# Coarser pieces of dense matrix work between the steps of a recurrent scan, and the decay and rate part of its preparation one round earlier

## The chip, the cores and the metric

One Trainium2 chip, all 8 cores, one launch. Each core runs the same program on its own share: one of the 8 prompts (2048 tokens of width 1024) and 16 of the 128 sample sequences (8 tokens each). No data passes between the cores. The time is the device time of the slowest core, in microseconds (us); the number to compare is the median of several runs.

## What is computed

One layer of a decoder with three branches that read the same normalized input. Cut to what matters:

```python
xn = rmsnorm(x)
proj = xn @ w_in                       # 1024 x 13440
h, b_gate, c_gate, g_conv, p_shift, g_rwkv, q_mem, g_mem, m_conv, m_rwkv, m_mem = split(proj)
y_conv = b_gate * conv3(c_gate * h) * silu(g_conv)
y_mem  = softmax(q_mem @ K_mem.T / 16) @ V_mem * silu(g_mem)       # 4 heads, 256 memory rows
# RWKV-7: 16 heads of 64; r, k, v from p_shift mixed with the token before
decay = exp(-exp(-softplus(-(w0 + tanh(wd) @ w_up)) - 0.5)); a = sigmoid(a0 + ad @ a_up)
for t:   # S is 64 x 64 for each head
    S = S * decay - (S @ kk) outer (kk * a) + v outer k ;  o = S @ r
y_rwkv = (groupnorm(o) + bonus) * silu(g_rwkv)
merged = sum_i sigmoid(m_i) * (y_i @ w_branch[i]);  y = rmsnorm(x + merged @ w_out)
```

## The kernel before, in words

The prompt is cut into 4 panels of 512 tokens. The scan goes in 72 rounds (`UNITS`), each for one pair of heads (128 rows) and 256 tokens, in chunks of 64 tokens; panel 2 has 8 more rounds for the sample sequences. A round has a head, where TensorE transposes four operands and multiplies them into the chunk matrices (`scan_head`, 0.0), six stages that invert the chunks' triangular matrices by repeated squaring (`stage_at(k)`, 3.4 + 1.25k, each with one step for head 0 and one 0.6 later for head 1), and a chain of four chunks (`chain_at(c)`, 11.8 + 1.8c) that carries the state: U is computed from the state M0, copied by VectorE (`("u", c)`), multiplied back (`("M", c)`), and added to the state by VectorE (`("m0", c)`, or `("mt", G)` and a scaling). The next round's first transposes wait for that last addition (`dve_sc`, "end").

Beside the scan of unit g each engine carries the preparation of unit g+1 (`prep`, its times are counted from the start of the round before its own) and the finishing of unit g-1 (`post`). The preparation computes decay and rate from two small matmuls (`wd`, `wa` in PSUM bank 2), two tanh on ScalarE (`tw`, `ta`), a scaling on GpSimd (`sg`), a cumulative sum on VectorE (`("S")`), two exp on ScalarE (`E`, `Ei`), and then r, k (matmul part `rk`, 16 matmuls of 256 columns) and v, gate (`vg`, 16 more) into the same bank 2. `rk` waits for `ta`, since it overwrites what `ta` reads.

All other matrix work is called dense: projections of the convolution and memory branches (`cv`, `mm`), the attention of the sample (`sa`), the merge with its gates (`mg`, `mgS`) and the output (`out`), as keys of mostly 8 matmuls of 512 columns, into PSUM banks 0 and 1 in turn. A key may start when the key two before it has been read.

Nothing is scheduled at run time. `Plan` deals the pieces of the dense keys in order to the places of `OPEN`; each program (`pe_program`, `act_program`, `dve_program`, `pool_program`, `sp_program`) merges its streams by the numbers that they yield (`in_order`), and this gives one fixed order for each engine. The numbers are units of plan, 20 in a round, not microseconds. In real time an engine takes its instructions in that order and each waits for its semaphores. The merge of a panel may start only 38 units after the start of the panel's last round, and the merge of the last panel follows the last round. So some rounds have no dense work, and behind the last round there is a stretch of dense work alone.

ScalarE's functions here need two tables: `ln` has one, `tanh` the other, and each change is an ACT_TABLE_LOAD just ahead of the function, behind the same wait.

## Time and profile before

| what | value |
|---|---|
| median of 3 runs | 2750.03 us (2749.15 to 2822.44) |
| profiled execution, its own time | 2765.62 us |
| its span on the slowest core, 7 | 2764.5 us (all cores: 2726.4 to 2764.5 us) |
| TensorE (PE) busy | 2249.5 us, 81% |
| VectorE (DVE) busy | 1444.6 us, 52% |
| ScalarE (ACT) busy | 1231.5 us, 45% |
| GpSimd (POOL) busy | 845.9 us, 31% |
| granted TensorE clock, mean | 0.837 on core 7, 0.863 on core 1 |

The profile is of one execution. Its time is 15.6 us over the median of the runs, and 1.1 us over its own span. PE is the engine of the matmuls and PEld that of its weight loads, which run beside them. A duration stands in the row, and in brackets the idle time of the engine before it and what ended it. In the rows of stretches, behind a stretch and its length stand each engine's busy us with its instructions, the granted clock, and the DMA engines' share and GB/s.

### The profile page before, as it was taken

The page shows a single profiled execution, that of the slowest core. Times are in us where ns is not written, and L with a number is a line of the kernel's source. Part 1 is how long each engine was busy: PE and PEld are TensorE (multiplying, and loading weights), DVE is VectorE, ACT ScalarE, POOL GpSimd, SP SyncE. Part 2 cuts the span into 40 slices and gives each one's busy share as a digit, 9 for nine tenths or more (in the row PEclk, how much of TensorE's full clock was granted, in tenths as well). Part 3 has the DMA queues.
Part 4 walks back from the last instruction along what each step waited for, and adds up shares of the span by engine and source line. Part 5 has one row for each costly group of instructions (what it writes and reads, how often), then busy time and mean ns, then how long its engine had stood idle before and what let it go on. Part 6 is the DMA issues. An engine that isn't in the chain of part 4 may idle for free.

```text
span 2764.5 us, 56059 instructions; the slowest of 8 cores (2726.4 to 2764.5 us)
## 1 busy us (share of the span) xinstructions
PE 2249.5 (81%) x21611; PEld 1205.9 (44%) x21611; DVE 1444.6 (52%) x3534; ACT 1231.5 (45%) x3109; POOL 845.9 (31%) x1534
## 2 busy tenths in 40 slices
PE   3788788776899888788888878766679998888898
PEld 2454444554444534334445333344434445434344
DVE  2555555444555556555555665654545444555532
ACT  3344444554554445444444444444445444444311
POOL 1332333332333232333333333322123332223221
PEclk9998998565899879989999888956579888888787
DMA  6356323761354353333554534411123333433474
GB/s 138 62 101 128 63 55 67 116 102 24 56 92 77 58 128 61 54 62 62 115 90 72 123 62 76 69 18 30 32 54 62 62 62 62 97 65 63 68 149 97
DMA packets 94829, 209.80 MB, mean 76 GB/s; under 512 B 40521, under 2 KB 42722, under 8 KB 94534
## 3 DMA queue, kind: packets, MB, share of 16 engines
q0 software_dynamic: 49744, 165.96, 36.0%
q1 hardware_dynamic: 44822, 40.26, 5.2%
q8 instruction: 175, 2.87, 0.4%
q14 instruction: 88, 0.72, 0.1%
HBM read 356.30 MB, written 15.82 MB: 135 GB/s over the span
## 4 chain that ended last, share of the span: by engine, by line
PE 58%; ACT 15%; DVE 15%; issue 7%; DMA 2%; POOL 2%; DVEq 0%; ACTq 0%; SPq 0%; POOLq 0%
PE ps L185 54%; PE ps L188 4%; ACT L191 3%; DVE s_dense L208 2%; ACT s_XZY L194 2%; DMA s_R<-cv 2%; DVE s_XZY L205 2%; ACT s_dense L191 2%; ACT s_mb L191 1%; DVE s_dense L217 1%; ACT s_w L191 1%; DVE s_M L201 1%; DVE s_xt L208 1%; ACT s_ta L191 1%; ACT s_rn L191 1%
## 5 line engine op out<-in xcount | busy, mean ns | idle before, releaser
L185 PE MATMUL ps<-s_xnT,s_ring 128*128 128x512 bf16 (+1 forms) x4384 | 1034.8, 369 | 85.5 <-ACT s_ta L191 59.2
L185 PEld LDWEIGHTS ps<-s_xnT,s_ring 128*128 128x128 bf16 x4384 | 387.5, 105 | 369.9 <-issue 158.4
L194 ACT CAST s_XZY<-ps 128x256 bf16<-128x256 f32 (+2 forms) x816 | 272.5, 338 | 336.2 <-PE ps L185 333.2
L224 POOL DMA_DIRECT2D s_ring<-wall x284 | 163.9, 579 | 719.2 <-PE ps L185 690.6
L185 PE MATMUL ps<-s_XZY 64*64 64x64 bf16 (+1 forms) x4704 | 216.1, 214 | 141.2 <-DVE s_XZY L205 122.6
L185 PEld LDWEIGHTS ps<-s_XZY 64*64 64x64 bf16 x4704 | 141.4, 113 | 312.3 <-DVE s_XZY L205 242.3
L191 ACT ACT_TABLE_LOAD x153 | 196.3, 1283 | 144.9 <-PE ps L185 122.0
L205 DVE TENSOR_TENSOR s_XZY<-ps,s_XZY 128x128 bf16<-128x128 f32 (+1 forms) x672 | 184.4, 283 | 142.4 <-ACT s_XZY L194 134.0
L191 ACT ACTIVATE s_dense<-ps 128x512 f32<-128x512 f32 (+1 forms) x208 | 121.0, 584 | 280.0 <-PE ps L185 279.2
L208 DVE SCALAR_TENSOR_TENSOR s_dense<-s_dense,ps 128x512 f32<-128x512 f32 (+2 forms) x176 | 116.7, 663 | 232.2 <-PE ps L185 138.6
L191 ACT ACTIVATE s_Mst<-s_Mtmp,s_EB 128x64 f32<-128x64 f32 x128 | 44.4, 347 | 208.4 <-DVE s_Mtmp L205 208.3
L208 DVE SCALAR_TENSOR_TENSOR s_r<-ps,s_omu,s_mb 128x256 f32<-128x256 f32 x64 | 31.0, 484 | 190.7 <-ACT s_mb L191 161.3
L205 POOL TENSOR_TENSOR s_yR<-s_ot,s_gs 128x256 bf16<-128x256 f32 x64 | 46.2, 722 | 248.3 <-DVE s_ot L208 248.2
L185 PE MATMUL ps<-s_U,s_tok 64*64 64x64 bf16 (+1 forms) x512 | 60.5, 233 | 69.9 <-DVE s_U L214 69.3
L194 ACT COPY s_tok<-ps 128x1024 bf16<-128x1024 bf16 (+1 forms) x72 | 69.4, 963 | 106.7 <-PE ps L188 106.7
L185 PE MATMUL ps<-s_M,s_WT 128*64 128x128 bf16 x256 | 68.7, 269 | 55.6 <-DVE s_M L205 24.5
L214 DVE CAST s_U<-ps 64x128 bf16<-64x128 f32 x272 | 76.1, 282 | 70.2 <-PE ps L185 66.6
L185 PEld LDWEIGHTS ps<-s_U,s_tok 64*64 64x64 bf16 (+1 forms) x512 | 29.7, 113 | 169.6 <-DVE s_U L214 111.0
L205 DVE TENSOR_TENSOR s_SBK<-ps,s_m 128x512 bf16<-128x512 f32 x128 | 82.7, 683 | 37.5 <-PE ps L185 37.4
L191 ACT ACTIVATE s_mb<-ps,s_vecs 128x256 f32<-128x256 f32 x192 | 92.9, 485 | 8.3 <-PE ps L185 4.9
L205 DVE TENSOR_TENSOR s_M<-ps,s_Mst 64x64 bf16<-64x64 f32 x256 | 56.5, 221 | 76.4 <-PE ps L185 72.9
L205 POOL TENSOR_TENSOR s_dense<-s_dense 128x512 f32<-128x512 f32 (+2 forms) x72 | 74.4, 1034 | 57.3 <-DVE s_dense L208 56.4
(245 smaller groups left out, 4363.6 us busy)
## 6 DMA issues: line engine op xcount, KB each, us to landing
s_ring<-wall POOLq DMA_DIRECT2D x284, 512.0 KB, 5.8
s_xt<-xall SPq DMA_DIRECT2D x34, 512.0 KB, 8.6
y<-s_xt SPq DMA_DIRECT2D x17, 512.0 KB, 3.3
s_R<-ck POOLq DMA_DIRECT2D x16, 512.0 KB, 6.2
s_R<-cv POOLq DMA_DIRECT2D x16, 512.0 KB, 6.5
s_R<-swkv SPq DMA_DIRECT2D x16, 256.0 KB, 5.0
wkvs<-s_R SPq DMA_DIRECT2D x16, 256.0 KB, 4.4
s_xt<-mem SPq DMA_DIRECT2D x2, 512.0 KB, 14.7
```

Of the source, the lines that this page charges most:

```text
L185: return self.put(self.e.matmul(out, lhsT, rhs, start=start, stop=stop))
L188: return self.put(self.e.transpose(out, in_, ident))
L191: return self.put(self.e.activation(out=out, in_=in_, func=func, **kw))
L194: return self.put(self.e.copy(out=out, in_=in_))
L201: return self.put(self.e.tensor_scalar(out=out, in0=in0, scalar1=s1, scalar2=None, op0=op0))
L205: return self.put(self.e.tensor_tensor(out=out, in0=in0, in1=in1, op=op))
L208: return self.put(self.e.scalar_tensor_tensor(out=out, in0=in0, scalar=s, in1=in1, op0=op0, op1=op1))
L214: return self.put(self.e.tensor_copy(out=out, in_=in_))
L217: return self.put(self.e.reciprocal(out=out, in_=in_))
L224: return self.e.dma_start(out=out, in_=in_)
```

## The change

The places of a round go from 30 to 16, and a piece from two matmuls to four: one place ahead of the stages, one behind each stage, one ahead of the chain and two in each chunk of the chain. Keys that had one piece of two matmuls (`s`, `den`, `o`) keep one, and the three pieces of a `mgS` key stay three. The pieces of the sample's attention, of the transposes and of the norms go from two to one. In the preparation, `wd`, `wa`, `tw`, `ta`, `sg` and `S` move into the preceding round, beside its last two chunks; `E` and `Ei` move from the stages to the start of the round; `rk` is issued in one run right behind the round's first matmuls, and `vg` in four parts, one between the two heads of each of the stages 1 to 4.

```diff
-OPEN = sorted([0.8, 1.2, 1.5] + [stage_at(k) + 0.95 for k in range(6)] + [3.2, 11.0, 11.15, 11.3, 11.6]
-        + [chain_at(c) + z for c in range(4) for z in (0.25, 0.45, 0.95, 1.3)])
+OPEN = ([3.2] + [stage_at(k) + 0.95 for k in range(6)] + [11.2]
+        + [chain_at(c) + z for c in range(4) for z in (0.3, 1.2)])
...
     z = T_END + 0.8
     while True:
         yield z
-        z += 0.45
+        z += 0.9
...
     def conv(self, p, j, xs="HCGB"):
         for x in xs:
-            self.main(("cv", p, j, x), 4)
+            self.main(("cv", p, j, x), 2)
 
     def mem(self, p, h, xs):
         for x in xs.split():
-            self.main(("mm", p, h, x), 4 if x[0] in "qg" else 1)
+            self.main(("mm", p, h, x), 2 if x[0] in "qg" else 1)
...
                 for x in "gb":
-                    self.main(("mg", p, ct, i, x), 4)
+                    self.main(("mg", p, ct, i, x), 2)
             if p == PS:
                 for x in "gb":
                     self.main(("mgS", ct, x), 3)
...
             for hf in range(2):
-                self.main(("out", pp, li, hf), 4)
+                self.main(("out", pp, li, hf), 2)
...
         for kc in range(8):
-            if kc % 2 == 0 and kc > 0:
-                yield z[kc // 2]
+            if kc == 4:
+                yield z[1]
             ins = mm(o[:, :], wt[:, kc, 128 * (a % 2):128 * (a % 2) + 128], K.xnT[p % 2][:, kc, :], kc == 0, kc == 7)
...
# pe_program, prep
-        yield 0.7
+        yield -3.8
         E.wait_ge(S["act_lora"], ("wd", "S" if u.sample else u.p))
...
-        yield 0.85
+        yield -3.6
         E.wait_ge(S["pe_pr"], (g, "wd"))
         mm(P[:, 256:256 + n], K.loraW[64:128, j * 128:(j + 1) * 128], wd[64:128, c0:c0 + n]).then_inc(S["pe_pr"].up((g, "wa")), 1)
...
-                yield ((1.75, 2.15, 2.45, 2.9), (6.2, 6.8, 7.45, 8.05))[part][q]
+                yield ((0.9, 1.0, 1.1, 1.2), (5.0, 6.2, 7.45, 8.7))[part][q]
...
# act_program, prep
-        yield 1.2
+        yield -3.4
         E.wait_ge(S["pe_pr"], (g, "wa"))
...
-        yield 1.6
+        yield -3.0
         if g >= 1:
-            E.wait_ge(S["dve_pr"], (g - 1, "T"))
+            E.wait_ge(S["dve_pr"], (g - 1, "B"))
             E.wait_ge(S["pool_pr"], (g - 1, "t7"))
...
# E and Ei: from 4.6 and 5.1 to 0.05 and 0.1, with the same waits; mv and tg: from 8.75 and 9.35 to 9.15 and 9.7
# dve_program, prep: S from 2.85 to -2.2, v and gs from 9.5 and 10.05 to 9.9 and 10.5
-        yield 2.85
+        yield -2.2
         E.wait_ge(S["pool_pr"], (g, "sg"))
...
# pool_program, prep
-        yield 1.9
+        yield -2.8
         E.wait_ge(S["act_pr"], (g, "tw"))
         ts(K.w[:, N], K.w[:, N], 0.5, ALU.mult, 0.5, ALU.add).then_inc(up((g, "sg")), 1)
-        yield 3.1
+        yield 1.2
...
-        yield 3.5
+        yield 1.6
         E.wait_ge(S["act_pr"], (g, "ta"))
         E.wait_ge(S["dve_pr"], (g, "S"))
```

## Rows read from the trace of the kernel before

**Rows 1.** Head of the page: span, each engine's busy time, the clock in tenths.
```profile
span 2764.5 us, 56059 instructions; the slowest of 8 cores (2726.4 to 2764.5 us)
PE 2249.5 (81%) x21611; PEld 1205.9 (44%) x21611; DVE 1444.6 (52%) x3534; ACT 1231.5 (45%) x3109; POOL 845.9 (31%) x1534
PEclk9998998565899879989999888956579888888787
```

**Rows 2.** Stretches by kind of round: busy us of PE, PEld, DVE, ACT, POOL.
```profile
81.30:466.60 385.30, 312.37 (x3216) 175.32 (x3215) 213.03 (x529) 175.25 (x443) 123.97 (x238) 0.90 0.41 77
937.40:1245.30 307.90, 250.50 (x2311) 123.54 (x2309) 180.38 (x419) 144.98 (x365) 95.11 (x180) 0.90 0.41 76
...
1781.30:2034.70 253.40, 170.98 (x1938) 105.48 (x1938) 133.60 (x354) 113.67 (x316) 64.66 (x128) 0.61 0.17 28
709.30:903.10 193.80, 177.03 (x1693) 86.99 (x1692) 101.25 (x268) 97.43 (x240) 67.20 (x120) 0.97 0.44 76
...
2066.20:2304.60 238.40, 219.36 (x2227) 117.46 (x2227) 119.43 (x315) 113.83 (x290) 77.74 (x137) 0.87 0.33 61
2567.00:2764.50 197.50, 179.56 (x901) 83.14 (x900) 70.42 (x118) 42.78 (x83) 51.46 (x69) 0.79 0.55 105
```

**Rows 3.** Waits of the whole span: total us, times, longest us.
```profile
PE ps L185 <- DVE s_XZY L205: 133.2, 181, 3.1
PE ps L185 <- ACT s_ta L191: 69.6, 56, 2.4
PE ps L185 <- DVE s_U L214: 69.3, 63, 3.9
...
PE ps L185 <- ACT s_XZY L194: 16.9, 49, 0.9
```

**Rows 4.** VectorE's own waits, whole span.
```profile
DVE s_r L208 <- ACT s_mb L191: 161.3, 54, 6.4
```

**Rows 5.** Timeline, a merge round's chain: before it, its last chunk, the next transpose.
```profile
890.15 0.26 PE L185 MATMUL ps<-s_XZY,s_tok 64*64 64x64 bf16 x8
...
900.35 0.48 DVE L208 SCALAR_TENSOR_TENSOR s_ot<-s_ot,s_hv,s_v 128x256 f32<-128x256 f32 x1
...
900.92 0.71 POOL L205 TENSOR_TENSOR s_yR<-s_ot,s_gs 128x256 bf16<-128x256 f32 x1 [1.12 <-DVE s_ot L208]
...
902.21 0.22 DVE L205 TENSOR_TENSOR s_Mtmp<-ps,s_Mst 128x64 f32<-128x64 f32 x1 [1.05 <-PE ps L185]
...
903.12 0.22 PE L188 MATMUL ps<-s_identb,s_AR 128*128 128x128 bf16 x1
```

**Rows 6.** Timeline, rounds without dense work: one's chain, the next one's head.
```profile
1881.02 0.26 PE L185 MATMUL ps<-s_XZY,s_tok 64*64 64x64 bf16 x8 [0.48 <-DVE s_XZY L205]
...
1889.94 0.29 PE L188 MATMUL ps<-s_identb,s_AR 128*128 128x128 bf16 x1 [0.68 <-DVE s_M L201]
...
1891.49 0.63 PE L185 MATMUL ps<-s_wdadS,s_loraW 64*128 64x128 bf16 x2
...
1892.26 1.28 ACT L191 ACT_TABLE_LOAD   x1 [0.23 <-PE ps L185]
1893.55 0.37 ACT L191 ACTIVATE s_w<-ps,s_hv 128x128 f32<-128x128 f32 x1
...
1894.01 0.30 POOL L202 TENSOR_SCALAR s_w<-s_w 128x128 f32<-128x128 f32 x1 [3.14 <-ACT s_w L191]
1894.23 1.03 PE L185 MATMUL ps<-s_xnS,s_ring 128*128 128x128 bf16 x8 [2.11 <-ACT s_ta L191]
...
1894.41 0.57 DVE L211 TENSOR_TENSOR_SCAN s_s<-s_maskS,s_w 128x128 f32<-128x128 bf16 x1 [1.51 <-POOL s_w L202]
```

**Rows 7.** Timeline, head of a body round: two small matmuls of the preparation and dense work between.
```profile
1127.40 0.28 PE L185 MATMUL ps<-s_wdad,s_loraW 64*128 64x256 bf16 x1
...
1128.15 0.28 PE L185 MATMUL ps<-s_wdad,s_loraW 64*128 64x256 bf16 x1
```

**Rows 8.** Tiles of the preparation and the table loads: ns min/median/max.
```profile
L191 ACT ACT_TABLE_LOAD  x153: 1283/1283/1283, 21.0 to 2746.4; - x153
...
L211 DVE TENSOR_TENSOR_SCAN s_s<-s_maskP,s_w x64: 675/840/931, 54.2 to 2533.7; 128x256 f32<-128x256 bf16 x64
```

More of the change, by code:

```diff
@@ L283, in open_places @@
     for u in UNITS:
-        for z in OPEN + ([19.6, 20.6, 21.4, 22.2, 23.0] if u.sample else []):
+        for z in OPEN + ([19.6, 20.8, 22.2] if u.sample else []):
             yield u.at + z
@@ L356, in head @@
             self.ln[key] = -220.0 + 8.0 * li
-            self.at[key] = [self.ln[key] + 2.0, self.ln[key] + 2.5]
+            self.at[key] = [self.ln[key] + 2.0]
             self.xuse.append(key)
@@ L361, in head @@
         key = ("nrm", "S", 0)
-        self.ln[key], self.at[key], self.xload[key] = -140.0, [-130.0, -129.5], -218.0
+        self.ln[key], self.at[key], self.xload[key] = -140.0, [-130.0], -218.0
         self.xuse.append(key)
         self.place(key)
-        self.at["lora", 0] = [-150.0, -149.5, -149.0, -148.5]
+        self.at["lora", 0] = [-150.0, -149.5]
         self.place(("lora", 0))
@@ L386, in main @@
                     break
-                self.put(q, 2)
+                self.put(q, 1)
             elif q[0] == "lora":
@@ L390, in main @@
                     break
-                self.put(q, 4)
+                self.put(q, 2)
             self.side.pop(0)
@@ L420, in attention @@
         if b < NB:
-            self.main(("sa", b, "k0"), 2)
-            self.main(("sa", b, "k1"), 2)
+            self.main(("sa", b, "k0"), 1)
+            self.main(("sa", b, "k1"), 1)
         if b > 0:
-            self.main(("sa", b - 1, "do"), 2)
+            self.main(("sa", b - 1, "do"), 1)
         if b < NB:
-            self.main(("sa", b, "s"), 2)
+            self.main(("sa", b, "s"), 1)
     def merge(self, p):
@@ L462, in body @@
             self.conv(0, j)
-            self.main(("cv", "S", j, "A"), 4)
+            self.main(("cv", "S", j, "A"), 2)
         for q in range(8):
             if q < 4:
-                self.main(("kt", q), 4)
-            self.main(("nat", q), 4)
+                self.main(("kt", q), 2)
+            self.main(("nat", q), 2)
         self.norms([("nrm", 1, li) for li in range(4)])
@@ L503, in rounds @@
             z = (UNITS[u.g - 1].at if u.g else -20.0)
[L504 to L505 removed]
+            self.use(("rk", u.p, u.j), z + 0.9, z + 1.3)
+            self.use(("vg", u.p, u.j), z + 4.9, z + 8.8)
     def wall(self, w):
@@ L622, in mem_kt @@
             for kc in range(8):
-                if kc % 4 == 0 and a + kc > 0:
-                    yield z[2 * a + kc // 4]
+                if kc == 0 and a == 1:
+                    yield z[1]
                 ins = mm(o[:, a * 256:a * 256 + 256], wt[:, kc, a * 128:a * 128 + 128], K.memnT[:, kc, :], kc == 0, kc == 7)
@@ L636, in mem_nat @@
             for kc in range(8):
-                if kc % 4 == 0 and mt + kc > 0:
-                    yield z[2 * mt + kc // 4]
+                if kc == 0 and mt == 1:
+                    yield z[1]
                 ins = mm(o[:, mt * 256:mt * 256 + 256], K.memnT[:, kc, mt * 128:mt * 128 + 128], wt[:, kc, :], kc == 0, kc == 7)
@@ L650, in conv @@
         for kc in range(8):
-            if kc % 2 == 0 and kc > 0:
-                yield z[kc // 2]
+            if kc == 4:
+                yield z[1]
             ins = mm(o[:, :], wt[:, kc, 128 * (a % 2):128 * (a % 2) + 128], K.xnT[p % 2][:, kc, :], kc == 0, kc == 7)
@@ L663, in conv_sample @@
         for a in range(4):
-            if a > 0:
-                yield z[a]
+            if a == 2:
+                yield z[1]
             wt = weights(("cv", 0, j, a // 2))
@@ L680, in mem @@
             for kc in range(8):
-                if kc % 2 == 0 and kc > 0:
-                    yield z[kc // 2]
+                if kc == 4:
+                    yield z[1]
                 ins = mm(o[:, :], wt[:, kc, dc * 128:dc * 128 + 128], K.xnT[p % 2][:, kc, :], kc == 0, kc == 7)
@@ L707, in mem_sample @@
         for a in range(4):
-            if a > 0:
-                yield z[a]
+            if a == 2:
+                yield z[1]
             wt = weights(("mm", 0, h, a // 2))
@@ L769, in merge @@
         for kc in range(8):
-            if kc % 2 == 0 and kc > 0:
-                yield z[kc // 2]
+            if kc == 4:
+                yield z[1]
             ins = mm(o[:, :], wt[:, kc, c:c + 128], src[:, kc, :], kc == 0, kc == 7)
@@ L804, in out @@
             for kc in range(8):
-                if kc % 4 == 0 and a + kc > 0:
-                    yield z[2 * a + kc // 4]
+                if kc == 0 and a == 1:
+                    yield z[1]
                 ins = mm(o[:, a * 256:a * 256 + 256], src[:, kc, li * 128:li * 128 + 128], wt[:, kc, :], kc == 0, kc == 7)
@@ L1336, in shift_part @@
             ins.then_inc(up((g, nm)), 1)
-        yield 3.4
-        E.wait_ge(S["pe_pr"], (g, "rk"))
-        E.wait_ge(S["pool_pr"], (g, "car"))
-        if u.sample and j > 0:
-            E.wait_ge(S["dve_pr"], (g - 3, "v"))
-        elif not u.sample and K.before[g] is not None:
-            E.wait_ge(S["dve_pr"], (K.before[g], "v"))
-        shift_part(0, "mr")
-        yield 4.05
-        shift_part(1, "mk")
-        yield 4.6
+        yield 0.05
         E.wait_ge(S["dve_pr"], (g, "S"))
@@ L1362, in prep @@
         act(eo, src, AF.Exp, scale=-C0).then_inc(up((g, "E")), 1)
-        yield 5.1
+        yield 0.1
         E.wait_ge(S["act_pr"], (g, "E"))
         act(K.s[:, N], K.s[:, N], AF.Exp, scale=C0, bias=K.lnhalf[:, 0:1]).then_inc(up((g, "Ei")), 1)
+        yield 3.4
+        E.wait_ge(S["pe_pr"], (g, "rk"))
+        E.wait_ge(S["pool_pr"], (g, "car"))
+        if u.sample and j > 0:
+            E.wait_ge(S["dve_pr"], (g - 3, "v"))
+        elif not u.sample and K.before[g] is not None:
+            E.wait_ge(S["dve_pr"], (K.before[g], "v"))
+        shift_part(0, "mr")
+        yield 4.05
+        shift_part(1, "mk")
         yield 5.7
@@ L1375, in prep @@
             S["act_pr"].mark((g, "raw"))
-        yield 9.35
+        yield 9.7
         if g >= 3:
@@ L1780, in prep @@
         mix(2, vt, "v")
-        yield 10.05
+        yield 10.5
         gs = K.gs[g % 3][:, N]
```

20 lines of the change are left out of this document (5 added, 15 removed).

## The prediction, made before the changed kernel ran

> **What bounds the kernel now.** I read the head of the page first: TensorE is busy 81% of the span, no other engine over 52%, and the clock digits fall to 5 and 6 in two places [rows 1]. So TensorE is near the bound, but about 515 us of its span are idle (2764.5 less 2249.5). The stretches by kind of round then show that this idle time is uneven [rows 2]. Counting the rounds by their first transposes, 709 to 903 us holds 6 rounds of merge work with 60 dense matmuls each: 32.3 us a round, TensorE 91% busy. 81 to 467 and 937 to 1245 us hold 18 rounds of convolution and memory work ("body" rounds below): 38.5 us a round, 81% busy, 7.2 us idle. 1781 to 2034 us holds 9 rounds with next to no dense work: 28.2 us a round, 67% busy, 9.2 us idle. So 60 dense matmuls of about 0.22 us cost a merge round only some 4 us over an empty one: there they lie in the waits of the scan. Empty rounds are bound by the latency of the scan, merge rounds nearly by TensorE, body rounds by neither alone. The waits say where TensorE stands still [rows 3]: for the stages (VectorE's additions and ScalarE's copies of XZY) 150.1 us, for the tanh of the rate 69.6 us, for the copies of U 69.3 us.
>
> **Part 1, the preparation's decay and rate leave the head.** Removed is TensorE's wait for `ta` ahead of `rk`, 69.6 us in 56 places [rows 3]. The timeline of an empty round shows its make [rows 6]: the small matmuls, a table load of 1.28 us, `tw`, `ta`, and 2.11 us of idle TensorE. After, `rk` follows the round's first matmuls at once; what is late next is the step `y`, which needs VectorE's masked product, and the 16 matmuls of `rk` stand over that. I count -69.6.
>
> The moved work comes back at the end of the round, and this is the disputed price. In VectorE's queue `S` now stands between the copy of U of the last chunk and the addition of the state, for which the next round's transposes wait. `S` waits for `sg` on GpSimd, `sg` for `tw` on ScalarE, and in ScalarE's queue the table load goes with `tw` wherever no dense tanh has come first. From the start of `wd` to the start of `S` an empty round shows 2.92 us [rows 6]; `S` itself takes 0.84 [rows 8]; so 3.8 us behind `wd`. `wd` goes out at the end of the third chunk, and the state's addition of the fourth is due about one chunk later: from the step ahead of the chain to the next transposes a merge round takes 12.97 us, 3.2 a chunk, and an empty one 8.92, 2.2 a chunk [rows 5, 6]. So where the load comes with it the addition is late by 0.6 us in a full round and by 1.6 in an empty one, some 2.0 with the pair of small matmuls ahead of it. Without the load the chain to `S` is 1.3 shorter and would fit, but `sg` is also queued on GpSimd behind the branch product yR of the unit finished last: in a merge round that ends at 901.63, `sg` (0.4) then ends at 902.03, `S` would run until about 902.9, and the addition now stands at 902.21 [rows 5]. That is 0.7 late, and for it wait the scaling of M0 and the transposes at 903.12. I take 2.0 (with a little less where the fill of the last chunk covers it: 1.7) for 17 rounds with empty or attention work, 29 us, and 0.5 for the other 55, 27 us: +56. The ends are 0 (all of it covered) and 2.0 in all 72 rounds, 144.
>
> The two small matmuls lose the dense pair that stood between them, and the second waits for the first. Starts 0.75 us apart with the dense pair between [rows 7]; without it I take 0.5 for a pair that was free: 0.3 us lost a round, half of it covered by waits of the chain, +11 (0 to 22).
>
> A rule on the table. In the rows a load takes 1283 ns, always [rows 8], and `tw` starts 0.01 us behind it; ahead of the load ScalarE was only waiting for TensorE [rows 6]. The Trainium skill (ScalarE: Activation LUTs, What ACT_TABLE_LOAD costs) puts a switch at 1283 ns of load and some 1380 ns of drain, 2.66 us in all. By that figure each of the loads ahead of `tw` (28 in the rounds before, of which [rows 6] has one) would cost 1.38 us more at the end of its round, an estimate of 39 us, and the total would be 39 us higher. The row agrees with the load and shows no drain beside it, so the sum goes by the row.
>
> **Part 2, E and Ei to the start, rk in one run, vg one part a stage.** VectorE's queue stands still 161.3 us ahead of the mix of r, for ScalarE's copies mb [rows 4], and the additions of the stages are queued behind that mix; the copies come late since `rk` does and since GpSimd's carry copies stand behind `sg` and the identities of the stages. All three come earlier after, and ScalarE loses two exp of 0.45 and 0.51 us from the first stages. Also each of the stages 1 to 4 gets four `vg` matmuls (0.43 us) between its heads, where before two stages had eight and two had none. So of the 150.1 us of waits in the stages I take half as gone, -75. Ends: 0, and -133 (the whole of the VectorE line).
>
> **Part 3, the grid.** Per round the stages have 28 dense matmuls instead of 18, the chain 32 instead of 34, the head 4 instead of 8. The work is the same; a stage's fill doubles to some 0.9 us, under which ScalarE's copy and VectorE's addition lie. That is in part 2's half. What changes besides is the number of rounds that the work fills. A round holds 16 times 4 = 64 matmuls instead of 60, so a merge takes 6.0 rounds instead of 6.4. But pieces that stay whole now take a larger share of a round: panel 2's merge with its 48 `mgS` pieces goes from 240 places in 30 (8.0 rounds) to 144 in 16 (9.0). It starts at plan time 1166, 15.3 rounds before the scan's end (1472); with the output (1.3) and a pad of 0.4 for a load there remain 5.6 rounds for panel 3's body before, 4.65 after, so that 45 of its 212 places are left over before (90 matmuls), and 41 of 116 after (150). So about 60 matmuls move behind the scan. There the row gives 197.5 us [rows 2], of which some 28 are the last round's scan (as an empty round); the rest is for 534 matmuls of 512 columns and 128 of 256, so 0.28 for one of 512: +17; in the rounds they are worth 0.22 each at most, -13. Together +4 (-13 to +17).
>
> **The sum.** -69.6 + 56 + 11 - 75 + 4 = -73.6. Against the profile's own 2765.6 that gives 2692; against the median of the runs, 2750.0, it gives 2676, a change of 2.7%. A measurement of this kernel tells about 2% from no change, so 2695 and 2805 are the limits.
>
> **Rivals.** *The wait only moves.* The place is VectorE's queue between the last copy of U and the last addition of the state; the price is 2.0 us in each round, 144 us. For it: `S` now hangs on three engines in a row, GpSimd's queue has products of about 1 us and waits for weights ahead of `sg`, and TensorE, with only four matmuls to do there, runs out. Against it: in merge and body rounds dense tanh brings the table back before `tw` in more than half, and a body round is 6 us longer than a merge round, so its chunks are longer too. It decides when `sg` comes more than about 2.5 us behind `wd` in nearly all rounds. With the stages giving only 25 back: -69.6 + 144 + 11 - 25 + 4 = +64, 2815.
>
> *Little comes through.* Body rounds are held by VectorE (59% busy in the second stretch) and by bank changes, not by the head; a key of two places is still read by the same queue. Then part 2 gives 25 only, and the sum is -69.6 + 56 + 11 - 25 + 4 = -24: 2726.
>
> *The clock comes with it.* The granted clock was 0.97 in the merge stretch at 91% busy, 0.90 in the body stretches at 81%, and 0.61 in the empty one at 67% [rows 2]; but 0.87 at 92% in the second merge, so it doesn't only rise. If the waits go and the clock in the 30 body rounds (1155 us at 38.5, 81% of it TensorE) rises from 0.90 to 0.97, their busy time falls by up to 7%, 65 us: 2611. The Trainium skill (TensorE: Matmul & The Clock Gate, What's actually happening) has the slow clock as the default and activity as what releases it; the rows agree in the empty stretch, where the clock is nearer the 1.2 than the 2.4 GHz.
>
> *The change doesn't do what it says*: the number of segments of dense work among the scan's small matmuls stays about the same (21 and 22 a round by the order of the numbers), so nothing is saved by fewer switches; I give that nothing.
>
> **How the numbers follow.** The forecast, 2676, has 0.45; the clock's 2611 has 0.10; little, 2726, has 0.25; the moved wait, 2815, has 0.20. The range goes from 2615 to 2800: it leaves out half of the clock's case and two thirds of the moved wait's. Faster by over 2%: 0.10 and 0.42 of the forecast's, 0.52. Slower by over 2%: 0.12 of the moved wait's. Within: 0.36.
>
> **What would show it.** TensorE's wait for `s_ta` gone from its list. `ACT_TABLE_LOAD` ahead of `s_w` behind the third chunk, and VectorE's wait of `s_s` for GpSimd's `s_w` (79.3 us in 59 places now, all of it free) ahead of the last `s_Mtmp` or `s_M`; if the transposes then wait over 100 us for `s_M`, the moved wait is right. The mix of r without its 161 us, and stage waits near 75 us. Empty rounds near 26.5 us, merge rounds near 31, body rounds near 37; more than 200 us behind the scan. The prediction is wrong if body rounds don't shorten, or if TensorE's waits for U grow by more than the head gives.

## The result and the profile after

| | before | after |
|---|---|---|
| median on the same chip | 2753.92 us (4 runs) | 2809.89 us (2800.91 to 2841.62, 4 runs) |
| ratio after to before | | 1.020, 95% interval 1.016 to 1.024 |
| span of the profiled execution | 2764.5 us, core 7 | 2810.2 us, core 6 |
| TensorE busy | 2249.5 us | 2213.7 us |

The changed kernel is 2.0% slower, forecast was 2.7% faster. The interval is clear of no change, but not of 2%. In some runs the cores of one die had a lower granted clock and took some per cent longer; the ratios leave these runs out, the medians don't. The head of its page answers to [rows 1]. 222 of its matmul records are missing, so its busy time is slightly low; the records of its weight loads (PEld), one for each matmul, are complete:

```profile
span 2810.2 us, 55843 instructions; the slowest of 8 cores (2787.1 to 2810.2 us)
PE 2213.7 (79%) x21389; PEld 1223.4 (44%) x21611; DVE 1430.0 (51%) x3534; ACT 1254.7 (45%) x3109; POOL 829.7 (30%) x1534
...
PEclk8897788766798887888999998876558899887999
```

The stretches by kind of round, for the same rounds as in [rows 2] and in the same order (body of panels 0 and 1; empty; merge; second merge; behind the last round's start):

```profile
82.70:500.90 418.20, 326.93 (x3183) 183.88 (x3217) 210.57 (x528) 181.26 (x445) 119.06 (x237) 0.83 0.38 71
998.50:1312.90 314.40, 248.76 (x2214) 123.02 (x2250) 178.87 (x417) 145.77 (x360) 95.92 (x181) 0.83 0.41 74
1866.90:2105.20 238.30, 166.37 (x1930) 106.07 (x1930) 128.04 (x352) 114.07 (x315) 60.55 (x126) 0.61 0.16 28
739.60:959.40 219.80, 189.98 (x1684) 92.24 (x1714) 104.96 (x271) 99.08 (x241) 69.22 (x124) 0.88 0.41 71
2137.30:2358.70 221.40, 196.59 (x2121) 111.81 (x2147) 115.63 (x311) 113.42 (x287) 71.96 (x131) 0.93 0.32 58
2619.40:2810.20 190.80, 162.70 (x947) 80.70 (x962) 73.27 (x125) 47.45 (x91) 55.38 (x77) 0.97 0.64 119
```

Where there is no dense work the forecast held: nine empty rounds went from 253.4 to 238.3 us, 26.5 a round, as forecast. Where there is, it went the other way. The 18 body rounds took 693.2 us and now take 732.6, the six merge rounds 193.8 and now 219.8, and in both the clock is lower (0.90 to 0.83, 0.97 to 0.88). Cores differ in clock. The merge stretch shows it most: a round of it took 36.6 us on core 6, the one shown, and 35.2 to 35.3 on the seven others. And the last stretch before, 197.5 us on core 7 in [rows 2], took 174 us on cores 0 to 5. So the kinds are best compared on one core. This table is worked out from core 0 of each profile, with a round counted from its first transposes to the next one's (mean us of a round; the last column is the total behind the start of the last round):

| kernel | body, 30 rounds | empty, 13 | merge of panels 0 and 1, 12 | behind the last start |
|---|---|---|---|---|
| before | 38.99 | 28.21 | 32.06 | 174.1 |
| after | 40.41 | 26.56 | 34.46 | 190.8 |

Split at the first step of the stages and at the step that makes WT, the body round is head 7.21, stages 12.52, chain 19.25 us before, and 4.93, 15.05, 20.43 after; the merge round 6.39, 10.66, 15.01 and 4.59, 12.34, 17.53. So the head gives about 2 us a round, as the loss of its dense work and of the wait for `ta` should; stages and chain take more than that back. The stages also hold ten more dense matmuls than before (28 for 18). TensorE's own waits over the whole span, against [rows 3]:

```profile
PE ps L185 <- DVE s_U L214: 104.2, 85, 4.9
PE ps L185 <- DVE s_XZY L205: 92.8, 134, 3.3
PE ps L185 <- DVE s_k L208: 53.7, 55, 5.4
...
PE ps L185 <- DVE s_M L201: 34.1, 40, 2.8
...
PE ps L188 <- DVE s_M L201: 29.3, 22, 2.7
PE ps L185 <- ACT s_WT L194: 28.3, 69, 1.2
```

The last two lines were these before:

```profile
PE ps L185 <- ACT s_WT L194: 9.3, 20, 1.0
...
PE ps L188 <- DVE s_M L201: 5.0, 7, 1.4
```

`s_ta` is gone but for one wait of 1.9 us, and XZY fell by 40 us. In their place stand U (69.3 before), a wait for `s_k` that the prediction never named, and the wait of the next round's transposes (L188) for the state, 29.3 where it was 5.0. On VectorE, the wait of [rows 4] is still there:

```profile
DVE s_r L208 <- ACT s_mb L191: 172.3, 53, 5.5
...
DVE s_s L211 <- POOL s_w L202: 47.1, 35, 2.0
```

One chunk of a merge round shows the rest. This is the timeline of the changed kernel on core 6, from the first chunk to the next round's transposes:

```profile
867.93 1.03 PE L185 MATMUL ps<-s_xnT,s_ring 128*128 128x512 bf16 x4
...
868.89 0.22 PE L185 MATMUL ps<-s_U,s_tok 64*64 64x64 bf16 x2
...
869.05 0.60 ACT L191 ACTIVATE s_dense<-ps 128x512 f32<-128x512 f32 x1 [1.73 <-PE ps L185]
...
869.67 1.28 ACT L191 ACT_TABLE_LOAD   x1
...
870.96 0.38 ACT L191 ACTIVATE s_rn<-ps 128x256 f32<-128x256 f32 x1
...
871.45 0.42 DVE L208 SCALAR_TENSOR_TENSOR s_v<-ps,s_v 128x256 f32<-128x256 f32 x1 [1.85 <-ACT s_rn L191]
...
872.51 0.29 DVE L214 CAST s_U<-ps 64x128 bf16<-64x128 f32 x1
...
872.85 0.22 PE L185 MATMUL ps<-s_U,s_tok 128*64 128x64 bf16 x2 [1.00 <-DVE s_U L214]
...
875.83 1.89 PE L185 MATMUL ps<-s_xnT,s_ring 128*128 128x512 bf16 x4
...
884.21 0.69 DVE L211 TENSOR_TENSOR_SCAN s_s<-s_maskP,s_w 128x256 f32<-128x256 bf16 x1
...
884.81 0.20 DVE L205 TENSOR_TENSOR s_Mtmp<-ps,s_Mst 128x64 f32<-128x64 f32 x1
```

Read it from the top. A gate key ends in chunk 0 (867.93); its tanh on ScalarE waits 1.73 us for it; only behind that tanh comes the table load for the two `ln`; VectorE waits 1.85 us for them, and in its queue the copy of U of chunk 1 stands behind. TensorE stands idle for 1.00 us until U is there, and the four dense matmuls that took 1.03 us at 867.93 take 1.89 at 875.83: 0.26 us each became 0.47. The granted clock was 1.00 from 867.0 to 872.8 us and 0.50, the lower of the two levels, from 875.8 to 877.8. At the end of the round `S` (884.21) runs just ahead of the state's addition, as foreseen.

### The profile page after: what moved, and what is told of

Its sections match the earlier page's. It is cut to its first block, busy times and chain, and to the rows that moved or that the text cites. A ratio compares the mean times of both kernels' runs of the same rounds, so it can differ in the third digit from the quotient of the medians.

```text
span 2810.2 us, 55843 instructions; the slowest of 8 cores (2787.1 to 2810.2 us)
## 1 busy us (share of the span) xinstructions
PE 2213.7 (79%) x21389; PEld 1223.4 (44%) x21611; DVE 1430.0 (51%) x3534; ACT 1254.7 (45%) x3109; POOL 829.7 (30%) x1534
## 4 chain that ended last, share of the span: by engine, by line
PE 54%; DVE 18%; ACT 12%; issue 8%; DMA 4%; POOL 3%; DVEq 0%; ACTq 0%; SPq 0%; POOLq 0%
PE ps L185 50%; PE ps L188 4%; ACT L191 3%; DVE s_dense L208 3%; DMA s_R<-cv 2%; ACT s_dense L191 1%; DVE s_dense L217 1%; DVE s_M L201 1%; ACT s_XZY L194 1%; ACT s_mb L191 1%; DVE s_XZY L205 1%; ACT s_rn L191 1%; DVE s_xt L208 1%; POOL s_dense L202 1%; DVE s_U L214 1%
## 5 line engine op out<-in xcount | busy, mean ns | idle before, releaser
L185 PE MATMUL ps<-s_xnT,s_ring 128*128 128x256 bf16 (+1 forms) x4225 | 972.3, 369 | 97.8 <-DVE s_k L208 52.2
L185 PEld LDWEIGHTS ps<-s_xnT,s_ring 128*128 128x128 bf16 x4384 | 407.4, 106 | 371.3 <-issue 110.2
L194 ACT CAST s_XZY<-ps 128x256 bf16<-128x256 f32 (+2 forms) x816 | 268.9, 333 | 401.7 <-PE ps L185 398.3
L191 ACT ACT_TABLE_LOAD x153 | 196.3, 1283 | 197.5 <-PE ps L185 173.5
L191 ACT ACTIVATE s_dense<-ps 128x512 f32<-128x512 f32 (+1 forms) x208 | 120.6, 582 | 246.6 <-PE ps L185 240.9
L185 PE MATMUL ps<-s_M,s_WT 128*64 128x128 bf16 x256 | 69.6, 272 | 75.0 <-DVE s_M L201 34.1
L208 DVE SCALAR_TENSOR_TENSOR s_r<-ps,s_omu,s_mb 128x256 f32<-128x256 f32 x64 | 30.9, 484 | 189.1 <-ACT s_mb L191 172.3
L191 ACT ACTIVATE s_mb<-ps,s_vecs 128x256 f32<-128x256 f32 x192 | 93.7, 489 | 28.7 <-PE ps L185 28.3
L205 POOL TENSOR_TENSOR s_w<-s_w,s_k 128x256 f32<-128x256 f32 (+1 forms) x72 | 49.9, 694 | 145.4 <-DVE s_k L208 144.8
```

What stands on the lines that cost most here:

```text
L185: return self.put(self.e.matmul(out, lhsT, rhs, start=start, stop=stop))
L191: return self.put(self.e.activation(out=out, in_=in_, func=func, **kw))
L194: return self.put(self.e.copy(out=out, in_=in_))
L205: return self.put(self.e.tensor_tensor(out=out, in0=in0, in1=in1, op=op))
L208: return self.put(self.e.scalar_tensor_tensor(out=out, in0=in0, scalar=s, in1=in1, op0=op0, op1=op1))
```

## The experiments

All ratios are to the kernel before on the same chip, with 95% intervals; 1% is 27.5 us. "Preparation" is the part of the diff in the four `prep` streams, "grid" the rest. Where two ratios are compared below, the difference carries the widths of both intervals.

**The two parts alone.** In the first expectations, theory G puts the loss on the grid, theory D on the preparation's work at the round's end, theory P on its later v and gate and the wait for k.

```diff
# e1_grid: before, with OPEN, the keys' piece counts and the yields inside keys as changed; prep as before
# e2_prep: before, with all four prep streams as changed; OPEN and pieces as before
```

> The kernel before with the grid alone: 16 places, pieces of four matmuls, the preparation as it was. Theory D (the moved decay part holds the end of the round): the grid is worth nothing or a little, 2730 to 2755 us. Theory G (the coarser grid itself makes stages and chain longer, 2.4 and 1.4 to 3.3 us a round): 2800 to 2850 us, since the head gives nothing back here. Theory P (the later v, gate and the k wait of the preparation): 2740 to 2765.

> The kernel before with the whole preparation part of the change, old grid of 30 places. Theory D: most of the loss is here, 2790 to 2830 us. Theory G: the head's gain comes through, 2690 to 2730 us. Theory P: as D, 2780 to 2820, but then the waits for k and for late gates grow and not those for M.

The grid alone: 2926.88 us, ratio 1.064 (1.061 to 1.066), slower than any theory had it. The preparation alone: 2688.64 us, ratio 0.978 (0.975 to 0.980), just below the range of theory G. The grid is the loss. Its waits, with the old preparation:

```profile
PE ps L185 <- DVE s_XZY L205: 150.5, 204, 4.8
PE ps L185 <- ACT s_ta L191: 113.8, 72, 3.7
PE ps L185 <- DVE s_U L214: 104.5, 85, 4.9
```

With only four dense matmuls left in the head little covers `ta`: 69.6 became 113.8. With the preparation moved this part of the price falls away, and 4.2% of the 6.4% remain. Core 0 of `e2_prep` and of the changed kernel shows where: of 114 us between them, 57 lie in the 30 body rounds, 41 in the 12 merge rounds, 10 in four rounds with the sample's attention and 13 behind the last round's start; the rest gave 7 back.

**Parts of the preparation.**

```diff
# e3_decay: before, with only wd, wa, tw, ta, sg and S moved
# e4_s_home: the changed kernel, with
-        yield -2.2   # S
+        yield 0.02
-        yield 0.05   # E, and Ei from 0.1 to 0.65
+        yield 0.6
```

> The kernel before with the decay and rate part alone moved (wd, wa, tw, ta, sg, S); E, Ei, rk, vg, v, gate and the grid as before. Theory D: the price without the gain of an early rk except the wait for ta: 2750 to 2800 us. Theory G: TensorE's wait for ta (70 us) goes and little comes back, 2700 to 2730. Theory P: 2700 to 2730, with e2 far slower than this one.

> The changed kernel with the cumulative sum S at the start of the next round instead of ahead of the last state addition in VectorE's queue (0.02 instead of -2.2), E and Ei behind it at 0.6 and 0.65, behind the copy of the transposes. Theory D: 50 to 100 us come back, 2710 to 2760. Theory G and theory P: 2795 to 2815, as the changed kernel.

`e3_decay` came to 2707.61 us (2669.91 to 2768.62), ratio 0.975 (0.966 to 0.984): the preparation's net gain is that of the part that leaves the head, and E, Ei, `rk` and `vg` together gave nothing that can be told from zero. That nothing is made of two halves, as TensorE's waits show, first in `e3_decay`, then in `e2_prep`:

```profile
PE ps L185 <- DVE s_XZY L205: 137.4, 189, 3.1
```

```profile
PE ps L185 <- DVE s_XZY L205: 68.5, 94, 2.8
PE ps L185 <- DVE s_k L208: 56.7, 63, 4.2
...
PE ps L185 <- DVE s_SBK L205: 28.8, 34, 3.4
```

With E, Ei, `rk` and `vg` moved as well, the stages' wait for XZY halves; the wait for k (1.6 us in `e3_decay`) and that for the masked product SBK (10.4) take as much.

`e4_s_home` came to 2769.68 us, 1.007 (1.005 to 1.009), between the ranges of the theories, so `S` at the end of the round costs 1.3%, 35 us (18 to 53). The same edit on the old grid, later:

> The preparation as changed and the old grid of 30 places (the faster of the two parts, 0.978 of before), with VectorE's cumulative sum S put back behind the first steps of the next round and E and Ei behind it. In the changed kernel this edit gave 40 us. Theory (S at the end of a round delays the addition of the state, whatever the grid): 25 to 45 us again, ratio to before 0.962 to 0.969. Rival (on the old grid eight dense matmuls in the head and more places in the chain already cover it): within 8 us of the preparation alone, 0.975 to 0.981.

2668.29 us, 0.969 (0.967 to 0.971): 24 us there (12 to 37). The transposes' wait for the state (L188, `s_M`) went with it, from 22.5 us in `e2_prep` to less than 6.

**Positions against sharing.** The next kernels keep the preparation as changed and have pieces of two matmuls.

```diff
# pairs: the 16 new places, each doubled (and so the three extra ones of the sample rounds)
+OPEN = sorted([3.2, 3.21] + [stage_at(k) + z for k in range(6) for z in (0.95, 0.96)] + [11.2, 11.21]
+        + [chain_at(c) + z for c in range(4) for z in (0.3, 0.31, 1.2, 1.21)])
# pairs_stage: head and stages as pairs, the old 16 places in the chain
# pairs_chain: the old places in head and stages, the chain as pairs
# pairs_small: pairs, and
-            self.main(("mm", p, h, x), 4 if x[0] in "qg" else 1)
+            self.main(("mm", p, h, x), 4 if x[0] in "qg" else 2)
# pairs_mgs: pairs, and the three pieces of a mgS key take 6 half places instead of 3
```

> The preparation as changed, the dense work in pieces of two matmuls as before, but at the places of the new grid: each of its 16 places is two places 0.01 apart, 32 in a round, so a place still offers four matmuls while a key that needs only two fills half of it. Theory places (where the dense matmuls lie in a round costs the time: 28 in the stages, none between the two heads, four at two points of each chunk): as slow as the changed kernel, 2790 to 2820, a ratio to before of 1.01 to 1.03. Theory pieces (pieces of four that cannot be divided cost it, by half-used places of the small keys and by keys that start later): close to the preparation alone, 2680 to 2710, ratio 0.975 to 0.985.

> As the run with pairs at the new places, but the chain has its old 16 places (0.25, 0.45, 0.95, 1.3 in each chunk); head and stages are as in the changed kernel (four matmuls behind each stage and none at 0.8 to 1.5). 32 places. Theory chain (two clumps of four in a chunk are set wrongly against the steps for U and M, and this costs the time): the loss goes, ratio to before 0.975 to 0.985. Theory stages (28 dense matmuls in the stages, where a stage then lasts longer than its additions need, and the head without any): the loss stays, ratio 1.01 to 1.02. Half each would give about 1.0.

> The counterpart: head and stages have their old places (three at 0.8 to 1.5, one behind each stage, the four about 11), the chain has the new ones (0.3 and 1.2 of each chunk, doubled, so clumps of four). 30 places. Theory chain: the loss stays, ratio to before 1.01 to 1.02, and the chain segment of a body round takes 20.4 us or more. Theory stages: the loss goes, ratio 0.975 to 0.985. If neither this run nor its counterpart loses, the two act only together, through the clock.

`pairs` 2720.09 us, 0.986 (0.978 to 0.993); `pairs_stage` 2711.95, 0.983 (0.975 to 0.990); `pairs_chain` 2687.04, 0.976 (0.967 to 0.985). The clumps of four in the chain cost nothing that shows; the positions in head and stages perhaps 0.7%, inside the intervals. Neither theory of position holds for the loss, and `pairs` lies between its own two: at the very same places, 3.4% (2.2 to 4.6) hang on how keys share them.

> The run with pairs at the new places came out at 0.986 of before where the changed kernel, with the same places, is at 1.020. Left between them is how the keys share the places: with pairs the second half of a place goes to the next key, in the changed kernel a key that has only one short piece (s, den, o of the memory branch, and each of the three pieces of mgS) holds a whole place. Here only the memory branch's short keys take both halves of a place again, everything else is as with pairs. Theory half-filled places: the body rounds of before's kind take 40.4 us instead of 38.9 and there is more work left in the attention rounds; 60 to 70 us of the 90 come back, a ratio to before of 1.007 to 1.015. Rival (pieces of four cost by themselves, whoever shares): no change from 0.986.

> As the run with pairs at the new places, but each piece of a mgS key holds both halves of its place, so the merge with the sample's outputs goes from 7.5 to 9 rounds and ends later. Theory half-filled places: work of panel 3 moves behind the scan, 616 dense matmuls there become about 660 to 690, and the stretch behind the last round's start goes from 166.5 us to 180 to 190; the rounds of that merge get cheaper by 0.5 us each at most; the total 10 to 20 us slower than with pairs, ratio 0.989 to 0.993. Rival: the work that moves out of these rounds makes them as much shorter, no change.

`pairs_small` 2795.77 us, 1.016 (1.014 to 1.018); `pairs_mgs` 2739.96, 0.996 (0.995 to 0.998), each a little slower than expected. When the memory branch's short keys take whole places, 3.0% are lost (2.1 to 4.0), and when mgS does, 1.1% (0.2 to 2.0). The stretches of the first ten rounds and of rounds 24 to 31, first of `pairs` (core 3), then of `pairs_small` (core 1):

```profile
82.80:483.50 400.70, 325.18 (x3344) 186.15 (x3343) 210.47 (x532) 187.43 (x452) 123.64 (x244) 0.86 0.44 81
957.50:1262.30 304.80, 243.86 (x2248) 120.83 (x2249) 180.00 (x417) 145.97 (x360) 96.10 (x181) 0.87 0.42 76
```

```profile
81.90:493.10 411.20, 331.75 (x3219) 183.45 (x3217) 211.29 (x528) 180.90 (x445) 119.16 (x237) 0.83 0.39 73
983.30:1294.70 311.40, 253.50 (x2249) 122.45 (x2249) 179.16 (x417) 145.44 (x360) 95.33 (x181) 0.82 0.41 75
```

The second pair holds 125 fewer matmuls in its first line and takes 10.5 us longer; with the same 2248 in its second line, 6.6 us longer, at a clock 0.05 lower. On core 0 the body rounds are 38.89 and 40.47 us, the latter as in the changed kernel (40.41). Core 0 is the fastest of `pairs`: its seven others take 39.3 to 39.5 us, where the changed kernel takes 40.5 to 40.8 there. Sharing wins back about 1.3 us a body round, 39 us in the 30.

**Is it the hole itself?** A short key of two matmuls leaves half of its place empty, a hole. Two edits of the changed kernel:

```diff
# after_ride: a short key of the memory branch takes no place, it follows the key before
+                self.at[key] = [self.end(self.order[-1]) + 0.02]
+                self.place(key)
# after_twice: its two matmuls are issued twice, the second time over the first (one of the loops)
-            for mt in range(2):
+            for mt in (0, 1, 0, 1):
```

> The changed kernel with its pieces of four and its 16 places, but the short keys of the memory branch (two matmuls each, 80 keys) take no place of their own: each follows the last piece of the key before it, so that such a place holds six matmuls. Theory half-filled places: the body rounds come back to about 38.9 us and the attention rounds to 35, ratio to before 0.985 to 0.995 (what is left of the loss is mgS). Rival (pieces of four that aren't divided are what costs): 1.01 to 1.02.

> The changed kernel, with the two matmuls of each short key of the memory branch issued twice into the same bank, the second time over the first: the result is the same, the half-filled places are full, and TensorE has 160 matmuls of 512 columns more. Theory waits (the half-empty place leaves the scan's waits without cover, and that time passes anyway): 160 matmuls for nothing, within 8 us of the changed kernel, ratio to before 1.015 to 1.024. Theory clock (the idle halves keep the clock down): faster than the changed kernel by 10 us or more. Rival (the rounds are bound by TensorE's work, not by waits): 160 times 0.25, 40 us slower, 1.034.

`after_ride` 2812.16 us, 1.016 (1.014 to 1.018); `after_twice` 2809.48, 1.021 (1.019 to 1.023). The second came out as expected: 160 more matmuls for nothing, so the time in those holes passes anyway. The first did not, it fell in its rival's range: without any hole the kernel is nearly as slow. On core 0 its body rounds take 41.27 us, the stages 15.94 of them, where places now hold six matmuls; its attention rounds got faster (35.8 us against 40.0). So filling the holes costs nothing, and taking them away in this form gains nothing in the body rounds. What `pairs` has and both others lack is that a short piece makes the next key start at the middle of a place; whether it's the even clumps of four or the changing alignment that helps the body rounds stays open.

**A place for WT.**

```diff
# fill_wt: the changed kernel, with the place ahead of the chain behind the step that makes WT
-OPEN = ([3.2] + [stage_at(k) + 0.95 for k in range(6)] + [11.2]
+OPEN = ([3.2] + [stage_at(k) + 0.95 for k in range(6)] + [11.6]
```

> The changed kernel with its one place ahead of the chain moved from 11.2 to 11.6, behind the step that makes WT, so that four dense matmuls cover VectorE's copy of WT. Theory cover: TensorE's wait for s_WT (28 us in 66 places in the changed kernel, 9 in 20 before) falls to 10, and the time by 15 to 20 us, 2790. Theory clump: the wait only moves to the step ahead of the place (s_XZY or s_M), nothing changes beyond 5 us.

2839.27 us, 1.032 (1.023 to 1.042), on the slower side of both theories, though the interval touches that of the changed kernel. The wait for `s_WT` (ScalarE's copy, L194) did fall, from 28.3 to 16.3 us, and XZY rose from 92.8 to 120.6.

```profile
PE ps L185 <- DVE s_XZY L205: 120.6, 142, 3.3
...
PE ps L185 <- ACT s_WT L194: 16.3, 32, 1.0
```

**Alignment in the merges.** A merge round took 34.46 us in the changed kernel, 34.16 in `pairs` and 31.07 in `e2_prep` and `pairs_chain`. It holds somewhat more on the new grid: 98.7 matmuls with streamed weights against 93.7 in `e2_prep` (weight loads on core 0). With 16 places and keys of two, a round has room for exactly eight keys, so each round has its keys' ends at the same places: every round is aligned alike. The next kernel keeps the 98.7 and moves only the ends.

```diff
# after_phase: the changed kernel, the merges of panels 0 and 1 start one place later
         while self.z < ready:
             self.z = next(self.places)
+        if p < 2:
+            self.z = next(self.places)
# after_ln: the changed kernel, the two ln and the two exp behind them ahead of that tanh
-        yield 12.5   # and 12.52, 13.0, 13.02 to 12.14, 12.16, 12.18
+        yield 12.12
```

> The changed kernel, but the merges of panels 0 and 1 start one place later, so that in their 12 full rounds the key that ended at the first place of chunk 0 (its tanh ahead of the ln on ScalarE) now ends at the second, its tanh behind them. Nothing else moves. Theory alignment (a tanh that waits for TensorE ahead of the ln makes the copy of U in chunk 1 late, the same way in each round, and the clock falls after it): the wait for U of 1.26 us a round goes, merge rounds go from 34.5 us to 32 to 33, 15 to 30 us in all, ratio to before 1.008 to 1.014. Rival (28 dense matmuls in the stages and the clumps make these rounds long whatever the phase): merge rounds 34 or more, ratio 1.018 to 1.022.

> The changed kernel with the two ln and the two exp behind them (at 12.5, 12.52, 13.0 and 13.02) moved ahead of the tanh of a key that ends at 12.1, to 12.12 to 12.18; all rounds. Theory alignment: the table load no longer waits for the dense matmuls of chunk 0, TensorE's wait for s_U falls from 104 us to about 70, the time by 20 to 40 us, ratio 1.005 to 1.013. Rival (the tanh then comes 2.6 us later, behind the load back, and the dense key two further on waits for its bank): the wait moves to s_dense, no change or slower, 1.018 to 1.03.

`after_phase` 2773.96 us, 1.008 (1.005 to 1.010): one place of delay in two merges gives 1.2%. On core 0 the twelve merge rounds go from 34.46 to 31.25 us, 38.6 in all, more than expected: nearly the whole of the 41 us. So neither the positions nor the greater number of matmuls made these rounds long. The six of panel 0 gave most, 35.23 to 30.28; the wait for U, 1.26 us a round in them, is no longer in their list. The stretch of these six rounds, 17 to 22, on core 0, first of the changed kernel, then of `after_phase`, and the latter's chunks 0 and 1 (core 4):

```profile
727.37:938.77 211.40, 179.98 (x1683) 89.97 (x1713) 104.95 (x271) 98.83 (x241) 69.19 (x124) 0.94 0.44 74
```

```profile
727.11:908.77 181.66, 170.76 (x1687) 88.41 (x1717) 104.47 (x269) 99.83 (x241) 66.70 (x122) 0.99 0.52 85
```

```profile
848.54 1.28 ACT L191 ACT_TABLE_LOAD   x1
...
849.13 1.03 PE L185 MATMUL ps<-s_xnT,s_ring 128*128 128x512 bf16 x4
...
849.83 0.38 ACT L191 ACTIVATE s_rn<-ps 128x256 f32<-128x256 f32 x1
...
850.08 0.22 PE L185 MATMUL ps<-s_U,s_tok 64*64 64x64 bf16 x2
...
851.69 0.29 DVE L214 CAST s_U<-ps 64x128 bf16<-64x128 f32 x1
...
852.98 0.22 PE L185 MATMUL ps<-s_U,s_tok 128*64 128x64 bf16 x2
```

The load now stands 1.54 us ahead of the U step of chunk 0 (848.54 to 850.08), where it stood 0.78 behind it (868.89 to 869.67); the copy of U of chunk 1 is ready 1.0 us before TensorE asks for it. Without that wait the clock of the stretch is 0.99 instead of 0.94, and TensorE is busy 94% of it instead of 85%.

`after_ln` came to 2793.19 us, 1.012 (1.007 to 1.017); its wait for U fell from 104 us to 80 (core 5). The time is at the slow edge of what was expected, and its interval touches that of the changed kernel. In panel 0's merge rounds the wait for U is gone here too, and yet they only go from 35.24 to 33.77 us (core 4 of both), and the wait for the state grows from 1.02 to 1.48 us a round. So the order of tanh and table load is a part of what one place of shift gives, 1.5 of 5.0 us a round; what gives the rest wasn't separated.

**The wait for k.** The first part of `vg` overwrites the bank from which VectorE mixes k.

```diff
# prep_shome_vg (on prep_shome) and after_vg (on the changed kernel)
-                yield ((0.9, 1.0, 1.1, 1.2), (5.0, 6.2, 7.45, 8.7))[part][q]
+                yield ((0.9, 1.0, 1.1, 1.2), (6.15, 6.2, 7.45, 8.7))[part][q]
```

> As the run before this one, with the first of the four parts of vg moved from between the two heads of stage 1 to stage 2, beside the second part. TensorE waits 55 us in some 55 to 60 places for VectorE's k ahead of that first part, since vg overwrites the bank that k is mixed from; before the change it stood 1.2 units later and did not wait. Theory: that wait falls below 15 us and the time by 20 to 40 us against the run without this edit. Rival: TensorE then waits as long for the stages' XZY, which follow k in VectorE's queue; no change beyond 8 us.

> The changed kernel with the first of the four parts of vg moved from stage 1 to stage 2, behind the identity of that stage, beside the second part. The wait for VectorE's k (54 us in 55 places) should fall below 15 us. Theory: the time falls by 15 to 40 us, ratio to before 1.005 to 1.014. Rival: TensorE waits for XZY instead, whose additions follow k on VectorE; within 5 us of the changed kernel.

`prep_shome_vg` gave 2661.85 us, from 2622.19 to 2731.68, no ratio; its wait for k is 1.6 us where `prep_shome` has 59.4. `after_vg` gave 2759.32, 1.004 (1.002 to 1.005), a little more than expected. The wait for k is gone from its list, and the time is 1.6%, 45 us (30 to 60) less, with U unchanged and XZY 15 us longer:

```profile
PE ps L185 <- DVE s_XZY L205: 107.8, 145, 5.6
PE ps L185 <- DVE s_U L214: 106.0, 84, 6.0
```

**All that helped, together.** `best2` is `prep_shome_vg` with the chain's places of `pairs_chain`.

> The fastest form so far (preparation as changed but for S, E and Ei, which stay behind the next round's first steps, and for the first part of vg, which stands in stage 2; pieces of two) with the four places of a chunk paired into two clumps of four matmuls, as in the run with the old head and stages and the new chain. The clumps alone made no difference measurable (0.976 against 0.978). Theory: 0.955 to 0.965 of before, 2625 to 2655. Rival (the single unclear run of this form was lucky, vg's place gives nothing): 0.967 to 0.972, as without the edit of vg.

2605.27 us (6 runs), 0.947 (0.945 to 0.948): 5.3% faster than before, more than expected. From `prep_shome` that is 2.2%, 62 us, for the place of `vg` and the chain's clumps together. The busy line of its page, and its stretches of body and merge rounds (core 1):

```profile
PE 2179.8 (84%) x21611; PEld 1202.0 (46%) x21611; DVE 1421.2 (55%) x3534; ACT 1248.4 (48%) x3109; POOL 823.8 (32%) x1534
```

```profile
83.70:459.70 376.00, 314.69 (x3214) 180.05 (x3213) 212.03 (x529) 179.13 (x443) 119.64 (x237) 0.88 0.42 79
894.20:1198.20 304.00, 255.89 (x2311) 127.41 (x2309) 178.21 (x419) 147.23 (x365) 92.22 (x179) 0.87 0.42 77
...
683.80:864.20 180.40, 173.34 (x1694) 87.47 (x1693) 100.17 (x269) 97.90 (x239) 65.11 (x120) 0.97 0.49 82
```

It keeps the old head and stages; merge rounds take 30.1 us there.

## Why the prediction was wrong

**The step that failed is part 3, the grid: +4 us, where the runs show about 116** (1.020 less 0.978 of 2750; 98 to 134 by the ends of the two intervals). It counted the matmuls, the rounds they fill and those left for the end. It took the fill of a stage and of a chunk as work that only has to be somewhere, and never followed where a key *ends*: there its reader takes its turn in ScalarE's or VectorE's queue. Shown in its place: the 41 us of the merge rounds are a matter of alignment, since one place of shift takes 38.6 of them back, 1.2% of the kernel. In the body rounds the way keys share places decides: the short keys' whole places cost 3.0%; by which wait they cost it stays open. Those of mgS cost 1.1%, most of it behind the last round's start (166.5 us in `pairs`, 191.7 in `pairs_mgs`, core 0). These percentages don't add up to a sum, since each edit shifts the alignment of what follows.

What part 3 did count was good. It had 60 matmuls moving behind the scan and +17 us; core 0 shows 58 more weight loads there (704 for 646), and 190.8 us instead of 174.1. The -13 for cheaper rounds hardly came: the eight rounds of panel 2's merge take 31.48 us where `e2_prep` has 31.69 (core 0), and the body rounds became dearer.

**Part 1** (-69.6, +56, +11; together -3) was too small in its gain. Moved alone with its price the decay part gave -2.5%, 69 us (45 to 93). The return at the round's end is real but was put too high: `S` costs 35 us on the new grid, 24 on the old, against 56. The picture of it, the scan just ahead of the last addition in a merge round, stands in the timeline as foreseen, and so does the transposes' wait for the state, though at 29.3 us. The load without a drain was right to go by the row: again 848.54 plus 1.28 and `s_rn` at 849.83. The Trainium skill (ScalarE: Activation LUTs, What ACT_TABLE_LOAD costs) has some 2.66 us for a switch; here the measurement decides.

**Part 2** (-75) came in the waits that it named and not in the time. The stages' waits were to go from 150.1 to 75 us, and with the preparation alone they are at 73.2 (68.5 for VectorE's XZY, 4.7 for ScalarE's). Two terms were put at nothing. The first is the wait for k: `vg` was costed only as a gain of cover, but its first part moved from 6.2 to 5.0, ahead of VectorE's k, and TensorE waits for it 56.7 us (53.7 in the changed kernel). That was to be found in the code: a part that overwrites a bank waits for the bank's last reader. The second is the wait for the masked product SBK, over which the 16 matmuls of `rk` were to stand: 28.8 us, 5.7 before. One of the reasons was wrong too: the mix of r waits for mb as long as ever, 172.3 us where it waited 161.3, so the stages' waits fell without it. Parts 1 and 2 missed in opposite directions, so that their sum, -78, looks close to the 62 us measured (56 to 68); that is luck.

**The rivals.** "The wait only moves" had the right sign and size (2815) and the wrong cause: its place costs 24 to 35 us, not 144. "The clock comes with it" was looked at from one side only: in body and merge rounds the clock went down, not up. The prediction had written that it would be wrong if body rounds didn't shorten, or if the waits for U grew by more than the head gives. The first happened, 38.99 to 40.41 us; the second did not, with 35 us more for U and 68 less for `ta`.

## What to carry to other kernels

When dense work is dealt to fixed places in an in-order schedule, its count per place says little: follow the last piece of each key to its reader, and see what stands behind that reader in the queue. If the pieces of a key divide the places of a round, the alignment is the same in every round, so one bad phase is paid each time; a shift by one place is a cheap edit to try. And list, for each instruction moved earlier, the last reader of what it overwrites.

## What the runs showed of the hardware

The granted clock fell behind a wait of TensorE's. In the changed kernel's merge round it was 1.00 up to the wait for U at 872.85 us and 0.50 three microseconds later, and four matmuls of 512 columns took 1.03 us ahead of the wait and 1.89 behind it. In the six rounds of that merge (core 0) the wait for U was 1.26 us a round, and with the keys' ends moved a round is 4.95 us shorter. Of these, 1.5 are less busy time, at a mean clock of 0.99 instead of 0.94, and 3.4 less idle time, of which U is the 1.26; how much of the other waits came from the lower clock wasn't separated. The Trainium skill (TensorE: Matmul & The Clock Gate, What's actually happening) has activity as what releases the fast clock; both stretches agree. Yet more matmuls alone bought no time: with 160 added in the holes, the clock of core 0's body rounds was 0.85 instead of 0.84 and the time the same, 2809.5 against 2809.9 us. The wait for ScalarE's WT copy was partly covered in `fill_wt`, and the kernel became no faster, by the ratios 1.2% slower; by its waits the cost is at XZY, but why four matmuls ahead of the WT step were worth more than four behind it wasn't separated.
